# Down products whose 384 columns are taken in alternating runs from two halves

**Profile.** One profiled execution on the slowest core, in us unless ns is written; L12 is line 12 of the kernel. 1 busy time (PEld: TensorE's weight loads), 2 busy tenths in 40 slices (PEclk: granted clock), 3 DMA queues, 4 the chain that ended last, 5 costly groups with the idle time before them and its releaser, 6 DMA issues.

```text
span 1634.9 us, 22924 instructions
## 1 busy us (share of the span) xinstructions
PE 1557.1 (95%) x9583; PEld 1434.9 (88%) x9583; DVE 982.4 (60%) x1368; ACT 490.3 (30%) x698; POOL 473.0 (29%) x213
## 2 busy tenths in 40 slices
PE   5889999999899798999899999999999999999996
PEld 1477899999899798999799999999999999999995
DVE  5656134787225347424888638855882786388835
ACT  2574123222432356434423102211221122022203
POOL 1665113111311187054322213222232222132210
PEclk9899999999999999999999999999999999999998
DMA  9753423433545695500111011110110111101102
GB/s 349 291 203 132 159 70 131 170 125 132 175 129 192 194 317 183 168 26 26 41 38 50 28 52 39 40 52 26 52 52 26 52 40 38 52 32 47 52 13 116
DMA packets 111193, 168.10 MB, mean 103 GB/s; under 512 B 6379, under 2 KB 88435, under 8 KB 105971
## 3 DMA queue, kind: packets, MB, share of 16 engines
q1 hardware_dynamic: 109039, 164.24, 29.0%
q10 hardware_dynamic: 2052, 2.40, 0.4%
HBM read 135.35 MB, written 31.27 MB: 102 GB/s over the span
## 4 chain that ended last, share of the span: by engine, by line
PE 56%; DVE 3%; ACT 1%; issue 0%; POOL 0%; ACTq 0%; DVEq 0%
PE psum L231 18%; PE psum L233 18%; PE psum L235 18%; DVE mlp_acc_a L3128 1%; DVE tail_scan_h L3008 1%; PE psum L3232 0%; PE psum L3392 0%; DVE mlp_h_lo L3014 0%; DVE w_raw L3197 0%; DVE mlp_h_lo L3002 0%; DVE mlp_acc_a L3197 0%; DVE tail_x L3152 0%; DVE mlp_h_lo L3059 0%; ACT tail_x L2905 0%; PE psum L3263 0%
## 5 line engine op out<-in xcount | busy, mean ns | idle before, releaser
L231 PE MATMUL psum<-mlp_h_hi,w_hi 128*128 128x384 f32 (+2 forms) x1248 | 305.1, 340 | 6.2 <-DVE mlp_acc_a L3128 3.5
L233 PE MATMUL psum<-mlp_h_lo,w_hi 128*128 128x384 f32 (+2 forms) x1248 | 301.4, 337 | 0.0
L235 PE MATMUL psum<-mlp_h_hi,w_lo 128*128 128x384 f32 (+2 forms) x1248 | 300.9, 336 | 0.0
L3128 DVE SCALAR_TENSOR_TENSOR w_raw<-psum,par,w_raw 128x945 f32<-128x945 f32 (+2 forms) x176 | 214.7, 1220 | 91.6 <-ACT w_raw L2949 87.9
L3128 DVE SCALAR_TENSOR_TENSOR mlp_acc_a<-psum,par,mlp_acc_a 128x945 f32<-128x945 f32 (+2 forms) x176 | 214.5, 1219 | 33.1 <-ACT mlp_acc_a L2949 29.9
L2720 POOL TENSOR_TENSOR w_lo<-w_raw,w_hi 128x2048 fp32r<-128x2048 f32 x32 | 148.2, 4630 | 288.3 <-ACT w_hi L2714 288.3
L231 PEld LDWEIGHTS psum<-mlp_h_hi,w_hi 128*128 128x128 f32 x1248 | 205.7, 189 | 25.3 <-issue 6.3
L233 PEld LDWEIGHTS psum<-mlp_h_lo,w_hi 128*128 128x128 f32 x1248 | 206.4, 189 | 15.3
L235 PEld LDWEIGHTS psum<-mlp_h_hi,w_lo 128*128 128x128 f32 x1248 | 206.2, 189 | 15.3
L3152 DVE SCALAR_TENSOR_TENSOR tail_x<-psum,mod,tail_x 128x384 f32<-128x384 f32 (+1 forms) x192 | 94.8, 515 | 128.3 <-PE psum L235 128.1
L231 PE MATMUL psum<-tail_g_hi,w_hi 128*128 128x384 f32 x480 | 160.3, 334 | 0.0
(11 more groups left out here) (383 smaller groups left out, 2499.6 us busy)
## 6 DMA issues: line engine op xcount, KB each, us to landing
w_raw<-ffn_w_up SPq DMA_DIRECT2D x22, 1024.0 KB, 4.9
filt_ada<-ada_w SPq DMA_DIRECT2D x16, 1024.0 KB, 9.2
w_raw<-w_in SPq DMA_DIRECT2D x13, 1024.0 KB, 5.7
w_raw<-ffn_w_down SPq DMA_DIRECT2D x11, 1024.0 KB, 4.9
scan_rows_spread<-scratch_scan_rows SPq DMA_DIRECT2D x18, 512.0 KB, 5.5
rownorm_ada<-ada_w SPq DMA_DIRECT2D x8, 1024.0 KB, 6.5
rownorm_x<-x_sample SPq DMA_DIRECT2D x8, 512.0 KB, 5.3
scratch_kt<-kt_spec SPq DMA_DIRECT2D x4, 1024.0 KB, 3.8
```

What stands on the lines that cost most here:

```text
L231: ins = nc.tensor.matmul(out, wh, x_hi(k, i), start=begin, stop=False)
L233: ins = nc.tensor.matmul(out, wh, x_lo(k, i), start=False, stop=False)
L235: ins = nc.tensor.matmul(out, wl, x_hi(k, i), start=False, stop=end)
L3128: ins = stt(out=out, in0=image(up_at)[:, r0 + dy:r1 + dy, c0 + dx:c1 + dx], scalar=weight(i, loc, t), in1=out, op0=ALU.mult, op1=ALU.add)
```

**Timings so far.**

| | before |
|---|---|
| times of two runs | 1636.39 and 1638.77 us |
| span of the profiled execution | 1634.9 us |
| TensorE busy (PE) | 1557.1 us, 95% of the span, 9583 matmuls |
| VectorE busy (DVE) | 982.4 us, 60% |
| chain that ended last | PE 56%, DVE 3%, ACT 1% |
| matmuls out of tail_g (down products of the five pairs) | 3 groups of 480, mean 334 ns |
| first and last start of the first of these groups | 909.7 and 1584.9 us |

**Reference program.**

```python
# D_MODEL = 1024, D_FF = 2816, 1024 + 128 tokens, float32
h = _rmsnorm(x, p['norm_ffn_w']) * (1 + scale_f) + shift_f
up = (h @ p['ffn_w_up']).reshape(B, rows, L // rows, 2 * D_FF)
up = _dwconv2d(up, p['ffn_conv_w'], p['ffn_conv_b']).reshape(B, L, 2 * D_FF)
a, val = jnp.split(up, 2, axis=-1)
x = x + gate_f * ((jax.nn.silu(a) * val) @ p['ffn_w_down'])
```

**Modification.** The 384 columns of the moving operand, and with them the 384 columns of the PSUM bank that is written, are taken through an access pattern that alternates between the first and the second 192 columns, e columns at a time: columns 0 to e-1, 192 to 192+e-1, e to 2e-1, and so on. Operand and output have the same order, so every result lies where it lay before. The pairs have e = 4, 16, 2, none (as before) and 64; the last 256 inner channels stay as before.

```diff
+        RUNS = (4, 16, 2, None, 64, None)
+
...
                 _, b = down_place(m)
                 if m >= 2:
                     pe.wait_ge(added, m - 1)
-                product(nc, [ps[:, 6 + m % 2, 0:BW]], lambda k: wh[:, k, c:c + P], lambda k: wl[:, k, c:c + P],
-                        lambda k, _: gh[:, k, b * BW:(b + 1) * BW], lambda k, _: gl[:, k, b * BW:(b + 1) * BW],
+
+                def in_runs(cut):
+                    e = RUNS[m // THIRDS]
+                    return cut.rearrange("p (h a e) -> p a h e", h=2, e=e) if e else cut
+
+                product(nc, [in_runs(ps[:, 6 + m % 2, 0:BW])], lambda k: wh[:, k, c:c + P], lambda k: wl[:, k, c:c + P],
+                        lambda k, _: in_runs(gh[:, k, b * BW:(b + 1) * BW]), lambda k, _: in_runs(gl[:, k, b * BW:(b + 1) * BW]),
                         chunks).then_inc(down_done, 1)
```

**Effect.** Change in run time: +1.9%.

| | before | after |
|---|---|---|
| median of two runs | 1637.58 us | 1668.68 us (1664.82 to 1672.55) |
| ratio | | 1.0194, 95% interval 1.0175 to 1.0213 |
| span of the profiled execution | 1634.9 us | 1670.6 us (own time 1672.55 us) |
| TensorE busy | 1557.1 us | 1593.1 us |

The account below looks back on a forecast made before the run. The prediction took TensorE to bound the kernel in the down products. With no gain from the new order and 1 us taken of at most 6 us for address jumps, it forecast 1639 us, range 1633 to 1690 us.

Parts of the forecast that it names:

- TensorE bounds the kernel there, so that any nanosecond of a down matmul goes into the end time: First pair's down products: TensorE busy 80.00 of 80.00 us, VectorE 39.09 us; matmul gains or losses reach end time nearly in full.
- The new order has nothing to gain, since matmuls go at one column a cycle plus 13 ns: Down matmuls: one each 0.173 us, about one column per cycle at 2.4 GHz plus some 13 ns, already the array's pace.
- Reads or writes may fall behind: Down matmuls: whether SBUF reads or PSUM writes lag when the address jumps every 2, 4, 16 or 64 columns.
- 0.06 ns a jump at most, from transposes that read every fourth column and took 1.12 us instead of 1.06 us for eight: Four changed pairs: jump cost scaled from transposes, at most 12, 6, 2 and 0.4 ns a matmul, 6 us in all.
- The even, aligned runs most likely keep the pace, 1 us: Four changed pairs: even, aligned runs most likely keep the pace, so 1 us of the estimated 6 us was taken.
- At half pace the runs of 2 alone cost 50 us, to about 1688 us: Strongest rival, pair with runs of 2: half-pace read or write doubles it, plus 50 us; slower by over 2% got 0.30.

**Why the prediction was right or wrong.**

The likeliest time was put at 1639 us, 1 us more than before; measured were 1668.68 us, 31 us more. The main cause of the 31 us is that TensorE reads its moving operand more slowly from SBUF when short runs of columns alternate between the two halves of the 384. Down matmuls start every 253.3 ns with runs of 2, 191.2 ns with runs of 4 and 180.0 ns with runs of 16, instead of every 173.3 ns; runs of 64 cost nothing (to within 0.4 ns a matmul). Over 288 matmuls each that is 23.1 + 5.2 + 1.9 = 30.2 us. With only the read in runs the kernel took 1666.55 us beside 1636.86 us before; with only the PSUM writes in runs it took 1635.68 us, no change; and with only the runs of 2 put back in order 1642.87 us beside 1636.41 us.

- "TensorE bounds the kernel there, so that any nanosecond of a down matmul goes into the end time": right. The distances between the starts of down matmuls account for 30.2 of 31.1 us, and TensorE was busy for 60.00 of 60.00 us at full clock amid the runs of 2.
- "The new order has nothing to gain, since matmuls go at one column a cycle plus 13 ns": right in sign for the orders of the change. As a rule it was not: single columns taken in turn from two halves started every 162.5 ns, 11 ns under the old order, so part of those 13 ns can be had. No pair of the change read so.
- "Reads or writes may fall behind": the right question. Only reads did.
- "0.06 ns a jump at most, from transposes that read every fourth column and took 1.12 us instead of 1.06 us for eight": this is the step that failed. It gave at most 12, 6, 2 and 0.4 ns a matmul, 6 us in all; measured were 80, 18, 7 and 0 ns, 30 us in all. Even all of its 6 us would have left the forecast 25 us short. Two things were wrong with it. The transposes were no measure of this read: when the down products read every fourth column as their moving operand, a matmul took 347 instead of 173 ns, 0.45 ns more a column against the 0.06 ns that the transposes show. The rows of the trace could have warned of it: in a row of a down product the moving operand stands first and the weights second (`tail_g_hi,w_hi`), and the transposes read `ident,head_stage`, so the strided data were the weights there and the identity moved. Their weight loads last 209 ns, against 140 ns for the transposes of adjacent columns:

  ```profile
  L976 PEld LDWEIGHTS psum<-ident,head_stage x32: 200/209/213, 216.7 to 258.7; 128*128 128x128 f32 x32
  ...
  L3232 PEld LDWEIGHTS psum<-ident,tail_scan_h x72: 138/140/143, 674.3 to 693.6; 128*128 128x128 f32 x72
  ```

  So the strided transposes have the longer weight loads, and the stride was never in a moving operand. Why only 7 or 8 ns of it show in the time was not tested; that the rest is hidden beside running matmuls is a guess. And price by number of jumps is no law: within the change itself a run of 2, 4, 16 and 64 cost 0.42, 0.19, 0.28 and 0 ns, 192 runs of 2 cost 80, 110, 173 or 167 ns a matmul, by whether they are taken in turn from 2, 3, 12 or 96 places (streams), and the order 0, 2, 1, 3 within a group of four costs nothing.
- "The even, aligned runs most likely keep the pace, 1 us": wrong, and from this the likeliest case of 1639 us came. Evenness and alignment don't protect: both the halves and the runs begin at multiples of the run length, and matmuls with runs of 2 took 46% longer.
- "At half pace the runs of 2 alone cost 50 us, to about 1688 us": the direction of this rival was right, a read that serves short runs more slowly, and its size more than twice too large: 80 ns a matmul, 23 us, at two thirds of the pace. Real half pace, near 340 ns, came only with more streams or with steps. The range, 1633 to 1690 us, held the time because this rival was in it, and not by the sum; that is luck as much as judgement. The chances (0.69 for within 2%, 0.30 for slower by more) can't be told apart here: the ratio of 1.0194 has an interval of 1.0175 to 1.0213, on both sides of 2%.

The Trainium skill, page "SBUF — State Buffer", section "Door 1: The DMA port swizzle (why `[64,N]` ≈ `[32,N]`)", tells of 16-byte cachelines, says that consecutive accesses within one go at full bandwidth, for which two hits a line are needed, and gives 4 fp32 as how far one can stride for free. By that rule, the trace agrees for columns 0, 2, 1, 3 of a group of four (173.3 ns), but not for the rest: runs of 2 and a step of 8 bytes have two hits in each line and took 253 and 340 ns, while single columns in turn from two halves never hit the same line twice running and took 162.5 ns. The same section of the Trainium skill and its page "PSUM — Partial Sum Buffer", section "Specifications (TRN2)", say that any non-contiguous PSUM pattern slows matmuls significantly; here writes in runs of 4, 16, 2 and 64 left 173.3 ns as they were, and for these orders the measurement decides. All of these runs keep columns together in twos at least; a write that separates every column was not tried.

What stays open is why runs of 2 from two halves cost 80 ns when single columns from the same two halves cost nothing. A read that keeps what it last read of a few streams would fit the single columns, which slow down with the number of streams (163, 205, 233 and 329 ns for 2, 4, 6 and 12), but not this; and the number of streams doesn't order the longer runs either, since runs of 16 took 176.5 ns from three streams and 180.0 ns from two. So the runs show that the cost is in the read and what each order costs, but no mechanism behind the prices.

**What to carry to other kernels.**

Keep the innermost run of a float32r moving operand long, in order: on a kernel bound by TensorE, runs of 2 from two places lengthened a 384-column matmul by 46%, runs of 4 by 10%, of 16 by 4%, runs of 64 not at all, and any step of 8, 16 or 64 bytes nearly doubled it. Where a permutation is needed, try it on the PSUM side, which took runs of 2 to 64 from two halves for nothing; a write that separates single columns has to be measured first. And take the price of an access pattern only from a row where the same operand of the same engine reads so: a strided weight load or transpose says little about a strided moving operand.

**What the runs showed of the hardware that was not expected.**

- Single columns in turn from two places (64, 256 or 768 bytes apart) are read faster than adjacent ones: a 384-column matmul every 162.5 ns instead of 173.3 ns, that is 2.5 ns over the 160 ns of 384 columns at 2.4 GHz instead of 13 ns.
- Steps of 8, 16 and 64 bytes cost nearly alike, 340, 347 and 327 ns, so the number of columns that 16 adjacent bytes give (2, 1, 1) doesn't set the pace there.
- Writing a PSUM bank in runs that alternate between its halves, down to runs of 2, changed nothing: ratio 1.0000 (0.9989 to 1.0011).
